# Gate exponentials, a copy, squares and two row units placed inside the first front of a decoder layer

**Profiler page.** How to read it: one execution, slowest core, us unless ns; L and a number is a source line. 1 busy time by engine, 2 the same in 40 slices (tenths; PEclk the granted TensorE clock), 3 DMA queues, 4 the chain that set the end, 5 groups by cost and what they waited for, 6 DMA issues and landing times.

```text
span 3252.3 us, 28757 instructions
## 1 busy us (share of the span) xinstructions
PE 2586.8 (80%) x7912; PEld 1394.7 (43%) x7912; DVE 2288.4 (70%) x4808; ACT 1353.3 (42%) x3634; POOL 1237.5 (38%) x1051
## 2 busy tenths in 40 slices
PE   8999789777877897878776898888877666667675
PEld 7774556353334463533343554553334222222222
DVE  2121588867767777787777777878776877687765
ACT  1132343584433434845333334854433333333333
POOL 0000244343434444344344444334445444444443
PEclk9999999888989999999898989999988898988888
DMA  5522699999999999999999999999999999999998
GB/s 222 209 65 119 265 391 419 388 413 398 421 393 421 421 418 404 389 421 417 418 408 421 406 409 402 380 393 413 421 406 421 421 421 421 421 410 414 418 421 335
DMA packets 184881, 1233.77 MB, mean 379 GB/s; under 512 B 21776, under 2 KB 30992, under 8 KB 39824
## 3 DMA queue, kind: packets, MB, share of 16 engines
q0 software_dynamic: 147456, 1073.81, 80.6%
q1 hardware_dynamic: 35536, 149.73, 11.7%
q10 hardware_dynamic: 1728, 8.39, 0.6%
HBM read 1215.34 MB, written 16.52 MB: 379 GB/s over the span
## 4 chain that ended last, share of the span: by engine, by line
DMA 38%; PE 30%; DVE 15%; ACT 6%; issue 5%; POOL 3%; DVEq 2%; ACTq 1%; SPq 0%; POOLq 0%
DMA rows<-in_experts,idx 37%; PE ps L1094 11%; PE ps L1134 6%; PE ps L1120 5%; DVE rows L1593 4%; DVE acc_v L1604 4%; POOL rows L734 3%; ACT L897 1%; PE ps L1159 1%; PE ps L1201 1%; PE ps L1191 1%; PE ps L1171 1%; ACT probs L897 1%; PE ps L1080 1%; ACT probT L908 1%
## 5 line engine op out<-in xcount | busy, mean ns | idle before, releaser
L734 POOL DMA_INDIRECT rows<-in_experts,idx x1024 | 1233.8, 1205 | 1989.3 <-PE ps L1094 871.1
L1094 PE MATMUL ps<-rows,diag 128*128 128x512 f32 x2712 | 1438.8, 668 | 493.9 <-ACT diag L787 452.7
L1593 DVE CUSTOM_DVE_ANT_0 rows<-rows,hn 128x1024 f32<-128x1024 f32 x1024 | 1237.1, 1223 | 583.0 <-DMA rows<-in_experts,idx 558.7
L1094 PEld LDWEIGHTS ps<-rows,diag 128*128 128x128 f32 x2712 | 540.4, 211 | 1229.8 <-ACT diag L787 699.2
L776 ACT ACTIVATE gelu<-dots 128x1 f32<-128x1 f32 x1024 | 206.9, 202 | 1416.0 <-DVE dots L1593 1395.8
L1604 DVE SCALAR_TENSOR_TENSOR acc_v<-rows,weight,acc_v 128x1024 f32<-128x1024 f32 x346 | 443.4, 1281 | 0.6 <-ACT weight L780 0.6
L1134 PE MATMUL ps<-T,wbuf 128*128 128x256 f32 x1536 | 371.1, 394 | 22.0 <-DVE T L1662 8.1
L1134 PEld LDWEIGHTS ps<-T,wbuf 128*128 128x128 f32 x1536 | 303.1, 198 | 115.5 <-issue 52.6
L780 ACT ACTIVATE weight<-gelu,gate 128x1 f32<-128x1 f32 x1024 | 301.7, 295 | 73.5 <-issue 2.2
L1120 PE MATMUL ps<-wbuf,T 128*128 128x512 f32 x640 | 308.1, 620 | 21.6 <-ACT T L949 17.2
L787 ACT ACTIVATE diag<-ident,weight 128x128 f32<-128x128 f32 x678 | 272.3, 402 | 57.4 <-issue 2.7
(11 more groups left out here) (207 smaller groups left out, 1883.4 us busy)
## 6 DMA issues: line engine op xcount, KB each, us to landing
wbuf<-in_w_conv SPq DMA_DIRECT2D x24, 1024.0 KB
wbuf<-in_w_o SPq DMA_DIRECT2D x16, 1024.0 KB
wbuf<-in_w_pq SPq DMA_DIRECT2D x16, 1024.0 KB
rows<-in_experts,idx POOLq DMA_INDIRECT x1024
wbuf<-cross_a SPq DMA_DIRECT2D x12, 1024.0 KB
wbuf<-cross_b SPq DMA_DIRECT2D x12, 1024.0 KB
wbuf<-in_w_cq SPq DMA_DIRECT2D x8, 768.0 KB
wbuf<-in_w_ckvr SPq DMA_DIRECT2D x8, 576.0 KB
```

The source lines that it names most:

```text
L734: pool.indirect_dma_start(out=rows[n % RR][:], out_offset=None, in_=w["experts"][:, :], in_offset=bass.IndirectOffsetOnAxis(ap=idx[:, b % ...
L1094: mm = pe.matmul(ps[:, 6 + half, :], diag[:, m % DIAGS, :], rows[n % RR][:, D + half * HALFC:D + (half + 1) * HALFC], start=(k == 0), stop ...
L1593: dve.tensor_tensor_reduce(out=rows[n % RR][:, 0:D], in0=rows[n % RR][:, 0:D], in1=hn[:, b % 3, :], scale=1.0, scalar=0.0, op0=ALU.mult, o ...
```

**Old kernel.**

| | before |
|---|---|
| time, median of 3 | 3246.99 us (3246.3 to 3254.75) |
| profiled execution: its time, its span | 3254.12 us, 3252.3 us |
| TensorE busy | 2586.8 us (80%) |
| VectorE busy | 2288.4 us (70%) |
| ScalarE busy | 1353.3 us (42%) |
| GpSimd busy | 1237.5 us (38%) |
| gathers of expert rows | 1024, together 1073.81 MB, 80.6% of the DMA engines' span |
| all DMA | 1233.77 MB, mean 379 GB/s |

**Reference program.**

```python
def peer_ffn(hn, w_pq, sub_keys, u_experts, v_experts):
    ...
    q = (xt @ w_pq).reshape(T, PEER_HEADS, 2, PEER_QDIM // 2)
    s = jnp.einsum('thcd,hcnd->thcn', q, sub_keys).astype(jnp.float32)
    s_top, i_top = lax.top_k(s, PEER_TOPK)
    ...
    best_s, best_pos = lax.top_k(cand_s, PEER_TOPK)
    experts = jnp.take_along_axis(cand_i, best_pos, axis=-1)
    gates = jax.nn.softmax(best_s, axis=-1).astype(hn.dtype)
    ...
        u_sel = jnp.take(u_experts, eb, axis=0)
        a = jax.nn.gelu(jnp.einsum('td,thkd->thk', xb, u_sel)) * gb
        v_sel = jnp.take(v_experts, eb, axis=0)
        return jnp.einsum('thk,thkd->td', a, v_sel)

for l in range(DEPTH):
    h = h + mixer_block(rmsnorm(h, g_mix[l]), ...)
    h = h + memory_xattn(rmsnorm(h, g_x[l]), rmsnorm(mem, g_mem[l]), ...)
    h = h + peer_ffn(rmsnorm(h, g_ffn[l]), w_pq[l], sub_keys[l], u_experts[l], v_experts[l])
return rmsnorm(h, g_final)
```

**Patch.** The first exponentials of the gates (head 0 of block 0), the copy of the stream that the expert sums are added to, and the squares and root of the next group's x are moved on ScalarE to the place between the copies of the first block's scores and the squares of the second block. On VectorE seven of the pieces in which head 1 is chosen stand between and behind the last two additions to the stream, and the scaling of the next x stands at the end of the first front. Two more row units are taken during the queries of the second block, and the later units of all fronts stand two units later in the order of rows. `roots` gives each root's place in the order in which ScalarE now makes them.

```diff
-FIRST_UNITS = 6
-ROOMS = [dict((stage, FIRST_UNITS // 2 if stage == "pq" else 0) for stage in ROOM)] + ...
+EARLY_UNITS = 2
+FIRST_UNITS = EARLY_UNITS + 6
+ROOMS = [dict((stage, 3 if stage == "pq" else 0) for stage in ROOM)] + ...
...
 def roots(g, n):
+    if (g, n) in ((0, 6), (1, 1)):
+        return 8 if g == 0 else 7
     return 1 + (n if g == 0 else 6 + (g - 1) * 4 + n)
...
# ScalarE
+            def exp_gates(part):
+                ...
             def row_work():
-                keep_h(0)
-                exp_gates(0)
                 for p in range(PAIRS + 5):
...
             def front(g, work):
+                if g > 1:
+                    enter(g)
                 if g:
-                    enter(g)
                     take(work, ROOMS[g]["x"])
...
                     for i in range(2, 4):
                         turned_out("pT", i, T2)
+                    keep_h(0)
+                    enter(1)
+                    exp_gates(0)
                     block_squares("cb", 1, 8, 16, 1.0, 0)
                     for i in range(2, 4):
                         turned_out("nT", i, T)
+                    take(work, EARLY_UNITS)
                     block_queries_out(1)
                     scores_out(1, 0)
...
# TensorE
-                def block_queries(b):
+                def block_queries(b, step=None):
...
-                    mm.then_inc(bank_set, 1)
+                                if m == 3 and q == 1 and k == 3:
+                                    mm.then_inc(bank_set, 1)
+                                if step:
+                                    step(8 * m + 4 * q + k)
...
-                    block_queries(1)
+                    block_queries(1, spaced(work, EARLY_UNITS, 32))
...
# VectorE
                     first = min(1, ROOMS[g]["x"])
                     take(work, first)
-                    scale_x(g)
+                    if g > 1:
+                        scale_x(g)
...
-                    for i in (1, 3):
-                        add_to_h(g, "cb", i)
+                    add_to_h(g, "cb", 1)
+                    for _ in range(4):
+                        piece(2)
+                    add_to_h(g, "cb", 3)
+                    for _ in range(3):
+                        piece(2)
                     inverse(17, 1, 6)
                     normed(1)
                     while parts_done[0] < 2:
                         piece(2)
+                    take(work, EARLY_UNITS)
+                    scale_x(1)
                     take(work, 2 * ROOMS[g]["pq"])
                     return
```

More of the change, by code:

```diff
@@ L78 @@
 FEWER = {"x": 3, "gc": 1, "hx": 1, "gb": 1, "wo": 1, "pT": 1, "nT": 2, "oT": 1, "ps": 1}
-FIRST_UNITS = 6
-ROOMS = [dict((stage, FIRST_UNITS // 2 if stage == "pq" else 0) for stage in ROOM)] + [dict((stage, n - (FEWER.get(stage, 0) if g == 1 else 0)) for stage, n in ROOM.items()) for g in range(1, NG)]
+EARLY_UNITS = 2
+FIRST_UNITS = EARLY_UNITS + 6
+ROOMS = [dict((stage, 3 if stage == "pq" else 0) for stage in ROOM)] + [dict((stage, n - (FEWER.get(stage, 0) if g == 1 else 0)) for stage, n in ROOM.items()) for g in range(1, NG)]
 STAGES = [("x", 1), ("xT", 2 * HB), ("c", 3), ("kr", 1), ("gc", 2), ("hx", 2), ("gb", 2), ("q", 2 * HB), ("kv", 2 * HB),
@@ L749, in keep_h @@
                 act.copy(acc_v[:, b % 2, :], h[:, b % HB, :]).then_inc(h_set, 1)
+            def exp_gates(part):
+                act.wait_ge(gate_in, part + 1)
+                act.activation(part_gates(part), part_gates(part), ACT.Exp).then_inc(gate_exp, 1)
             def row_work():
-                def exp_gates(part):
-                    act.wait_ge(gate_in, part + 1)
-                    act.activation(part_gates(part), part_gates(part), ACT.Exp).then_inc(gate_exp, 1)
-                keep_h(0)
-                exp_gates(0)
                 for p in range(PAIRS + 5):
```

**After the run.** The edit hardly moved the run time (-0.38%).

The changed kernel took 3237.5 us (median of 9 runs, 3232.46 to 3242.64) against 3250.04 us before on the same chip: ratio 0.9962, 95% interval 0.9951 to 0.9974, so 12.5 us faster by the medians. Instructions and busy times hardly change (TensorE 2582.6 us, VectorE 2289.5 us, ScalarE 1353.3 us), and exactly the same 1233.77 MB are moved. What has gone is time in which little or nothing was moved.

A forecast was written before the change was run, and what follows sets the result against it. The prediction took the DMA engines to bound the kernel from about 345 us on. Idle pieces 1.4 + 7.1 + 0.6 + 1.3 = 10.4 us, of which 8.5 gained: 3247.0 - 8.5 = 3238.5 us, range 3229 to 3248.

The forecast's parts named there:

- the forecast's account of the hole: End of first front: eight gathers have landed, no row is used until the last queries' weights arrive; 10.4 us idle DMA.
- DMA bounds what follows, so gathers moved ahead count nearly one for one: From about 345 us on: DMA engines bound the kernel, so bytes moved into idle DMA time come off the end.
- a gain of 8.5 us out of 10.4 us of idle DMA time: End of first front: four early gathers, 4.2 MB or 10.1 us, just cover the hole; 8.5 us taken as gain.
- The discount of 1.9 us: Same hole: won't close wholly, as rows 10 and 11 await the weights and new gathers share DMA with that load.
- TensorE waits 6.67 us for these weights: Second block's queries: the moved units' matmuls were to fall largely into TensorE's 6.67 us wait for the last weights.
- ScalarE pays nothing for the moved work: First front: copy, squares, roots and exponentials, about 7 us, fit where ScalarE stood idle for 14.87 us.
- The early squares and scaling are worth at most 1.3 us: Start of second front: TensorE freed about 6 us sooner, but DMA was 0.94 busy, so at most 1.3 us.
- The way to slower: A late row holds up ScalarE's copy and TensorE; two-unit shift moves later stages, ending at 3258 us; slower 0.07.

**Why the prediction came out right, and which of its steps missed.**

**Main cause.** The change closes a stretch in which the DMA engines had nothing to move. A row unit is two rows of expert work, and a row's buffer comes free for a new gather only when the row has been used. With all else kept and only the two row units moved behind the first front, the kernel took 3243.67 us against 3235.3 us with the units in their place: 8.4 us hang on where these two units stand. With the units but without the early squares and scaling it took 3236.73 us, practically the whole gain. From the kernel before to the changed one, the DMA engines' share from 345 to 445 us rose from 0.89 to 1.00, and the ninth gather, for which one of the 8 buffers must come free, waited 13.02 us instead of 24.27.

TensorE's timeline shows why (start us, length us, and in brackets the idle time before and who ended it). Before, the first row (L1094) stands behind queries (L1134) that wait for the last weights, and starts at 373.00 us:

```profile
363.06 1.16 PE L1397 MATMUL ps<-wbuf,T 64*128 64x128 f32 x16 [0.77 <-ACT T L981]
364.15 1.99 PE L1134 MATMUL ps<-T,wbuf 128*128 128x256 f32 x8
369.04 4.17 PE L1134 MATMUL ps<-T,wbuf 128*128 128x256 f32 x12 [2.89 <-DMA wbuf<-in_w_pq]
373.00 4.02 PE L1094 MATMUL ps<-rows,diag 128*128 128x512 f32 x8
```

After, it (L1100) stands ahead of these queries (L1140) and starts at 364.16 us:

```profile
364.16 3.60 PE L1100 MATMUL ps<-rows,diag 128*128 128x512 f32 x8
368.78 1.99 PE L1140 MATMUL ps<-T,wbuf 128*128 128x256 f32 x8
371.45 0.70 PE L1140 MATMUL ps<-T,wbuf 128*128 128x256 f32 x2 [0.68 <-DMA wbuf<-in_w_pq]
```

So the forecast's account of the hole, that no row is used until the last weights are there, was right. ScalarE's late exponential was not what held the rows for most of this time: with everything moved but the two units, the first row still started at 372.41 us and the ninth gather waited 21.84 us, 2.4 us less than before.

**DMA bounds what follows, so gathers moved ahead count nearly one for one: right, within the noise.** In four kernels (the change without the two units, with them behind the first front, without the early squares and scaling, and whole, run again), closed idle DMA time of 4, 5, 10 and 11 us came out as 4.5, 5.2, 12.1 and 13.6 us at the end, more than 2700 us later, each gain with an interval of 3 to 4 us either way. From 445 us on, the DMA engines are 1.01 busy before and 1.00 after. From 445 to 490 us one core moves 422 GB/s in both kernels, while TensorE is busy 40.82 and 42.36 of 45 us:

```profile
445.00:490.00 45.00, 40.82 (x155) 26.16 (x154) 32.05 (x110) 17.06 (x49) 16.69 (x16) 1.00 1.01 422
```

```profile
445.00:490.00 45.00, 42.36 (x158) 27.62 (x157) 36.95 (x97) 13.67 (x46) 18.27 (x17) 0.96 1.01 422
```

The Trainium skill, in "DMA: Bandwidth & Descriptors", section Bandwidth, states 425 GB/s for a load of 16 MB with the pair's other core idle. This trace comes near it, with 422 GB/s for gathers of 1.05 MB each, several at a time.

**The size, a gain of 8.5 us out of 10.4 us of idle DMA time: too small, and this is the term that missed.** The discount of 1.9 us rested on rows 10 and 11 waiting for the last weights of the queries and on the new gathers sharing the DMA engines with that load. Both happen, and neither leaves a hole of that size: GpSimd does wait 4.71 us before the eleventh gather, but other transfers are landing meanwhile (the weights until 371.4 us), and from 370 to 380 us DMA is 0.96 busy. The load of the weights took 7.05 us instead of 6.67. By the shares, 10.1 of the counted 10.4 us between 358 and 422 us closed, and the stretch from 422 to 445 us, left out of the sum, rose from 0.97 to 1.01 besides.

Measured was a gain of 12.5 us; its interval (8.4 to 15.9 us) just reaches 8.5, that of the second measurement (13.6 us; 9.4 to 17.2) does not. That the time itself, 3237.5 us, lies only 1.0 us from the forecast 3238.5 us is partly luck: the forecast started from 3247.0 us, and beside the changed kernel the one before took 3250.04 us. The kernel became faster by 0.38%, where the forecast held a change within 0.3% slightly likelier than a larger gain (0.48 against 0.45).

**"TensorE waits 6.67 us for these weights": misread, without harm.** The 6.67 us are a piece of the chain of waits, the time from the issue of the load to its landing, and not an engine's idle time. TensorE waited for the weights for only 2.89 us of it (and 0.77 us for a copy by ScalarE), and ran scores and queries in the rest; after, 0.68 us of the wait are left. The two rows' matmuls took 3.60 us, so they did not all fit into idle time. It cost nothing that the time shows, and the DMA engines, not TensorE, bound what followed.

The Trainium skill, "DMA: Bandwidth & Descriptors", section Issuing engines are not separate DMA queues, says that DMAs started by different engines run on the same 16 DMA engines and interleave. The trace fits this, and the price of sharing looks small: the 1 MB of weights, issued by SyncE, took 6.67 and 7.05 us from issue to landing beside the gathers that GpSimd issues. In the first 341 us of the kernel before, where no gather runs, three loads of other weights of the same size took 5.4 us (median, the last figure of the line):

```profile
wbuf<-in_w_xo SPq DMA_DIRECT2D x3, 1024.0 KB, 5.4
```

**ScalarE pays nothing for the moved work: right.** Copy, squares, root and exponential took 6.7 us of the 14.87 us that it had stood idle, and 8.31 us stayed idle. ScalarE now waited for VectorE's sum as before.

**The early squares and scaling are worth at most 1.3 us: not contradicted on top of the units, not tried alone.** The kernel without them took 3236.73 us, with them 3235.3 us on the same chip; their ranges overlap, so this difference isn't told from none. Without the two units, all the rest of the change (early squares and scaling, but also the copy, the exponential and the pieces of head 1) was worth 4.5 us (ratio 0.9986, interval 0.9976 to 0.9996); how much of that is the scaling's no run shows. The 12.1 us of the kernel without squares and scaling and these 4.5 us make not 16.6 but 13.6 us together. That fits parts that draw on the same 11 us of idle DMA time, and the two kernels also share the copy, the exponential and the pieces.

**The way to slower (engines held up in order, every later stage shifted by two units): did not come.** ScalarE copied the second block's queries right behind the second unit, and the kernel with the same shift but the units elsewhere was faster than before, not slower.

VectorE's longest waits between 345 and 445 us (us in total, times, longest) changed too, but they don't tell the gain. Before:

```profile
DVE rinv L1654 <- ACT std L742: 11.7, 1, 11.7
DVE gsum L1568 <- ACT gate L755: 5.5, 1, 5.5
```

after:

```profile
DVE rows L1602 <- DMA rows<-in_experts,idx: 13.3, 12, 3.1
```

and with everything moved but the two units:

```profile
DVE rows L1602 <- DMA rows<-in_experts,idx: 16.3, 12, 3.2
```

The two waits before, for ScalarE's root and exponential, ended at 404.11 and 367.80 us, on either side of the hole. And the kernel without the two units waits for the gathers even longer than the changed one, though it keeps the hole and gains only 4.5 us.

**What to carry to other kernels.**

Where a long stretch is bound by DMA, look for the last hole ahead of it and ask what would free one buffer sooner; an idle share times its length was a fair forecast of the gain here, to within 3 to 4 us, and a discount needs a reason that shows as idle DMA time. Count such holes once: two changes that fill the same hole can't both have it. A piece of the chain of waits is not an engine's idle time; take that from the engine's own waits.

**What the runs showed that was not expected.**

The share of busy time and the bytes moved don't go together: from 400 to 422 us the share rose from 0.94 to 1.02, 8%, but the rate from 366 to 420 GB/s, 15%. The DMA engines counted as busy there before moved less per busy us. What slowed them was not tried, so it stays open. By bytes, the changed kernel had moved about 5.3 MB more than the one before by 445 us (386 against 336 GB/s from 340 us on), which at the 410 GB/s of the rest is an estimated 12.8 us, close to the measured 12.5 us. By the share from 340 us on it would be 9.5 us. With one profile of each kernel, this shows no more than that the bytes are worth a look beside the share.
